# Turning 64x64 blocks in a chunked recurrence: products with an identity in the array's quarters in place of whole transposes

**Profiler page.** One profiled execution on the slowest core, in us unless ns is written; L12 is line 12 of the kernel. 1 busy time (PEld: TensorE's weight loads), 2 busy tenths in 40 slices (PEclk: granted clock), 3 DMA queues, 4 the chain that ended last, 5 costly groups with the idle time before them and its releaser, 6 DMA issues.

```text
span 4034.0 us, 75677 instructions
## 1 busy us (share of the span) xinstructions
PE 3786.6 (94%) x32379; PEld 2908.3 (72%) x32379; DVE 2410.5 (60%) x2842; ACT 1702.4 (42%) x2124; POOL 122.7 (3%) x143
## 2 busy tenths in 40 slices
PE   7988989999998997999999798987999999999999
PEld 5867877888876766876886576445777777777776
DVE  5976765422313865666343434635777777777776
ACT  3246652100112356653002343534665665665664
POOL 0000000000000000000000000000000000000000
PEclk8998999999999998999999899997999999999999
DMA  5440002111122530003222322105899999999997
GB/s 232 157 157 3 4 4 96 61 62 63 57 79 79 203 143 33 4 4 116 94 94 94 113 71 108 53 32 191 311 342 356 343 342 357 345 344 354 347 343 263
DMA packets 113939, 650.76 MB, mean 161 GB/s; under 512 B 14926, under 2 KB 14926, under 8 KB 55952
## 3 DMA queue, kind: packets, MB, share of 16 engines
q1 hardware_dynamic: 101344, 610.54, 40.2%
q0 software_dynamic: 12320, 36.12, 3.3%
HBM read 637.35 MB, written 26.93 MB: 165 GB/s over the span
## 4 chain that ended last, share of the span: by engine, by line
PE 84%; DVE 7%; ACT 6%; issue 1%; DMA 1%; SPq 0%; DVEq 0%; ACTq 0%
PE psum L886 51%; PE psum L1715 18%; PE psum L1741 5%; PE psum L1732 4%; PE psum L1077 2%; DVE work L1892 1%; PE psum L1708 1%; DVE work L2505 1%; ACT work L2986 1%; PE psum L1699 1%; PE psum L1689 1%; ACT work L2990 1%; PE psum L1560 1%; DVE ring_parts L1945 0%; DMA ring<-stream 0%
## 5 line engine op out<-in xcount | busy, mean ns | idle before, releaser
L886 PE MATMUL psum<-ht_parts,ahead_parts 128*128 128x512 f32 (+1 forms) x2224 | 756.7, 355 | 2.7 <-DVE ht_parts L1860 2.0
L886 PE MATMUL psum<-work_parts,ring_parts 128*128 128x512 f32 (+1 forms) x1696 | 609.2, 360 | 0.0
L886 PE MATMUL psum<-work_parts,ahead_parts 128*128 128x512 f32 (+1 forms) x1600 | 564.3, 362 | 18.4 <-ACT work_parts L2818 15.6
L886 PEld LDWEIGHTS psum<-ht_parts,ahead_parts 128*128 128x128 f32 x2224 | 412.3, 188 | 71.7 <-DVE ht_parts L1860 3.4
L886 PE MATMUL psum<-work 64*64 64x64 f32 (+3 forms) x9526 | 372.8, 246 | 59.5 <-ACT work L2990 31.1
L886 PEld LDWEIGHTS psum<-work 64*64 64x64 f32 (+2 forms) x9526 | 276.1, 140 | 144.9 <-issue 93.6
L886 PEld LDWEIGHTS psum<-work_parts,ring_parts 128*128 128x128 f32 x1696 | 322.7, 190 | 52.3 <-issue 1.7
L886 PEld LDWEIGHTS psum<-work_parts,ahead_parts 128*128 128x128 f32 x1600 | 302.5, 190 | 71.2 <-issue 24.0
L1715 PE MATMUL psum<-work_parts 128*128 128x512 f32 x1024 | 273.6, 394 | 0.0
L2630 DVE TENSOR_TENSOR ring_parts<-ring,work_parts 128x2048 fp32r<-128x2048 f32 x97 | 221.8, 2287 | 77.6 <-ACT work_parts L3347 77.6
L3111 ACT ACTIVATE work<-psum 128x512 f32<-128x512 f32 x44 | 26.3, 598 | 548.2 <-PE psum L886 548.2
(11 more groups left out here) (368 smaller groups left out, 6306.1 us busy)
## 6 DMA issues: line engine op xcount, KB each, us to landing
ring<-stream SPq DMA_DIRECT2D x192, 1024.0 KB, 4.8
ring<-w_in SPq DMA_DIRECT2D x192, 1024.0 KB, 6.7
ht<-w_in SPq DMA_DIRECT2D x64, 1024.0 KB, 6.0
ht<-w_out SPq DMA_DIRECT2D x64, 1024.0 KB, 7.3
ring<-w_out SPq DMA_DIRECT2D x64, 1024.0 KB, 7.1
xt<-x_wide SPq DMA_DIRECT2D x8, 391.5 KB, 14.8
xt<-x_wide POOLq DMA_DIRECT2D x1, 3132.0 KB, 10.5
xt_rows<-xt POOLq DMA_DIRECT2D x8, 391.5 KB, 2.7
```

Of the source, the lines that this page charges most:

```text
L886: mm = pe.matmul(*args, **kwargs)
```

**Old kernel.**

| | before |
|---|---|
| time, median of 3 | 4035.81 us |
| profiled execution, span | 4034.0 us |
| TensorE matmul busy | 3786.6 us (94%) |
| VectorE busy | 2410.5 us (60%) |
| ScalarE busy | 1702.4 us (42%) |
| TensorE, share of the chain that ended last | 84% |
| transposes (L1077), share of that chain | 2% |

**Task.**

```python
def wkv_scan(r, k, v, decay, kk, a, s0, reverse, emit):
    xs = tuple(jnp.swapaxes(t, 0, 1) for t in (r, k, v, decay, kk, kk * a))

    def step(s, inp):
        r_t, k_t, v_t, w_t, kk_t, b_t = inp
        sa = -jnp.einsum("bhvk,bhk->bhv", s, kk_t)
        s = (s * w_t[:, :, None, :] + sa[..., None] * b_t[:, :, None, :]
             + v_t[..., None] * k_t[:, :, None, :])
        y = jnp.einsum("bhvk,bhk->bhv", s, r_t) if emit else None
        return s, y

    s_fin, ys = lax.scan(step, s0, xs, reverse=reverse)
    return (jnp.swapaxes(ys, 0, 1) if emit else None), s_fin
```

**Change tried.** Each group of four 128x128 transposes becomes sixteen products of a 64x64 block with a 64x64 identity, spread over the four quarters of the array. The turned blocks then stand in columns 0:256 or 256:512 of two banks rather than in one whole bank, so the banks of t, kt, z, q3 and vb are shared in another way, and three waits (`kept`) are added.

```diff
-                def turned_tiles(bank, src):
-                    dst = psum[:, bank, :].rearrange("p (j k c) -> p j k c", j=2, k=4)
+                def turned_tiles(bank, off, src):
                     for p in range(4):
-                        mm = pe.transpose(dst[:, :, p, :], src.rearrange("p j k c -> p k j c")[:, p].rearrange("p j c -> p (j c)"), ident)
+                        for h in range(2):
+                            for g in range(2):
+                                mm = matmul(psum[hs[g], bank + h, off + 64 * p:off + 64 * p + 64], src[hs[h], g, p, :], id64[hs[h]], start=True, stop=True)
                     return mm
...
-                    quarters("q3", 2 if i else 4, 0, [(keys_of(i), by_head(R_bh[i % 2]))], "into")
+                    quarters("q3", 2 if i else 4, 256 if i else 0, [(keys_of(i), by_head(R_bh[i % 2]))], "into")
...
-                    turned_tiles(4, R_v)
-                    turned_tiles(5, R_bh[i % 2]).then_inc(for_pe["vb"], 1)
+                    turned_tiles(4, 0, R_v)
+                    turned_tiles(4, 256, R_bh[i % 2]).then_inc(for_pe["vb"], 1)
...
-                    turned_tiles(3, R_kh[i % 2]).then_inc(for_pe["kt"], 1)
+                    turned_tiles(2, 256, R_kh[i % 2]).then_inc(for_pe["kt"], 1)
...
                 def x_turned(i, n):
+                    if n == 0 and c0 + i:
+                        kept("z", c0 + i)
+                    if n == 2:
+                        kept("kt", c0 + i + 1)
                     if n == 4 and i + 1 < NCHUNK:
                         kept("q3", c0 + i + 2)
-                    turned_tiles(2, R_x[i % 2]).then_inc(for_pe["t"], 1)
+                    turned_tiles(2, 0, R_x[i % 2]).then_inc(for_pe["t"], 1)
...
                 def last_z(i):
                     kept("w", NL * (c0 + i) + NL)
                     kept("t", NL * (c0 + i) + NL)
+                    if i + 1 < NCHUNK:
+                        kept("q3", c0 + i + 2)
...
-                                mm = matmul(psum[r, 3, 256 * g + 64 * p:256 * g + 64 * p + 64], R_w[r, g, p, :], R_z[i % 2][r, g, p, :], start=True, stop=True)
+                                mm = matmul(psum[r, 2 + g, 256 + 64 * p:256 + 64 * p + 64], R_w[r, g, p, :], R_z[i % 2][r, g, p, :], start=True, stop=True)
...
                 def level(i, n):
                     copied("w", NL * (c0 + i) + n + 1, 0, 0, R_w)
-                    turned_copy("t", NL * (c0 + i) + n + 1, 2, R_z[i % 2])
+                    copied("t", NL * (c0 + i) + n + 1, 2, 0, R_z[i % 2])
```

More of the change, by code:

```diff
@@ L2129, in start_x @@
                     dve.wait_ge(for_pe["q3"], c0 + i + 1)
-                    bank = 2 if i else 4
-                    ps = psum[:, bank:bank + 2, 0:256].rearrange("p r (k c) -> p r k c", k=4)
+                    bank, off = (2, 256) if i else (4, 0)
+                    ps = psum[:, bank:bank + 2, off:off + 256].rearrange("p r (k c) -> p r k c", k=4)
                     dve.copy_predicated(R_x[i % 2], low[:, 0:1].to_broadcast([P, 2, 4, C]), ps).then_inc(read_of["q3"], 1)
@@ L2139, in last_z @@
                     dve.wait_ge(for_pe["z"], c0 + i + 1)
-                    ps = psum[:, 3, :].rearrange("p (g k c) -> p g k c", g=2, k=4)
+                    ps = psum[:, 2:4, 256:512].rearrange("p g (k c) -> p g k c", k=4)
                     dve.copy_predicated(R_z[i % 2], low_z.to_broadcast([P, 2, 4, C]), ps).then_inc(read_of["z"], 1)
@@ L2986, in copied @@
                     fn(dst, psum[:, bank:bank + 2, off:off + 256].rearrange("p g (k c) -> p g k c", k=4), ACT.Copy).then_inc(read_of[name], 1)
-                def turned_copy(name, n, bank, dst):
-                    act.wait_ge(for_pe[name], n)
-                    fn(flat8(dst), psum[:, bank, :].rearrange("p (k c) -> p k c", k=8), ACT.Copy).then_inc(read_of[name], 1)
                 def level(i, n):
                     copied("w", NL * (c0 + i) + n + 1, 0, 0, R_w)
-                    turned_copy("t", NL * (c0 + i) + n + 1, 2, R_z[i % 2])
+                    copied("t", NL * (c0 + i) + n + 1, 2, 0, R_z[i % 2])
                 def values(i):
                     act.wait_ge(for_pe["vb"], c0 + i + 1)
-                    fn(R_vb[i % 2], psum[:, 4:6, :].rearrange("p h (r k) -> p h r k", r=2), ACT.Copy).then_inc(read_of["vb"], 1)
+                    fn(R_vb[i % 2], psum[:, 4:6, :].rearrange("p r (h k) -> p h r k", h=2), ACT.Copy).then_inc(read_of["vb"], 1)
                 def squares_of_conv(first, last):
@@ L3059, in recurrence @@
                         logs_of_conv(3, 4)
-                    turned_copy("kt", c0 + i + 1, 3, R_ktk[i % 2])
+                    copied("kt", c0 + i + 1, 2, 256, R_ktk[i % 2])
                     if i == 0:
```

**Predicted.** The prediction took TensorE to set the recurrence's pace: 1.0 us a chunk gained at five joints, less 0.25 for z and 0.15 for the longer stream, net 0.6 us in 24 chunks, about 15 us, so 4021 us, range 4004 to 4040.

**Effect.** The edit cost 3.0% of the run time.

The change made the kernel slower: 4154.72 us, median of 4 runs, against 4037.72 us before, a ratio of 1.0296 with a 95% interval of 1.0284 to 1.0308. The profiled execution after took 4151.8 us, 117.8 us more than before.

What follows compares the result with a forecast made beforehand.

Steps and rivals of the forecast that it cites:

- the longer stream: TensorE, each chunk of the recurrence: 224 more instruction pairs, a third more, charged at 0.15 us a chunk for unexplained gaps.
- TensorE sets the pace of the recurrence: Recurrence, 46 us of the chain of waits: TensorE's 64x64 products hold 61.5%, whole transposes 14.7%, so its gains should reach the end.
- the joint gets cheaper: TensorE, quarter products followed by a turn: the pair falls from 1.21 us to 0.94 to 1.16, 0.05 to 0.27 less.
- the seven joints: Product-then-turn pairs in each chunk; gains at about two end in waits for ScalarE's copies, five count at 0.2 us each.
- the wait for z: First turn of each chunk must wait until VectorE has read z, a cost of 0.25 us a chunk.
- The case against: Recurrence: one more 1.10 us gap each chunk while copies swallow half the gain, 20 us lost, 4056 us; slower had 0.18.

**Why the prediction was wrong.**

The main cause: TensorE ran out of instructions. A turn was four pairs of weight load and matmul and became 32, in about the same time on the array. With 42 more blocks of 256 instructions to bring, TensorE's gaps without a shown reason rose from 4.2 to 61.1 us in a stretch of 280 us. A chunk went from 22.5 to 27.9 us (247.2 and 307.4 us over eleven chunks), and the two recurrences lost 118.3 us, the whole of the 117.8 us by which the profiled run was longer. The prediction had a term for the longer stream, 0.15 us a chunk; it measured 5.8, and that is the step that failed.

**That TensorE sets the pace of the recurrence** was right, but its share of the chain of waits was taken for time of the array. TensorE's pace had two parts, the array's and that of the instruction stream, and the second was near its limit already. In stretches of 64x64 products without any wait, put into the kernel before, a block of 128 pairs took 2.09 us to run and the next one started 3.46 or 3.73 us after it had started. The kernel before ran 7468 pairs in 240 us of the recurrence, 4.1 us for 128 and about 700 in a chunk of 22.5 us, just above that. The whole transposes, at 0.58 us for four pairs, were part of what left the time for the next block to come. With 224 pairs more in the same 22.5 us it would have been 3.1 us for 128, less than a block needs; measured after the change are 7915 pairs in 240 us, 3.9 us for 128, with the gaps.

**That the joint gets cheaper**, a 64x64 product of 32 instructions followed by a turn by 0.05 to 0.27 us, was right. Such a product and its turn took mostly 1.21 us from start to start before. After the change, counted over both recurrences, 27 could be read with no gap in their midst: 14 took 0.93 to 0.99 us, two about 1.1, seven 1.27 or 1.28 (a value that 16 of 71 had before the change too), and four longer. Where two turns follow each other nothing is won: 64 turning instructions took 1.13 us (566.38 to 567.51), and the eight whole transposes in their place 1.02 us before,

```profile
568.80 1.09 PE L1077 MATMUL psum<-con,work 128*128 128x128 f32 x8
...
569.82 0.69 PE L886 MATMUL psum<-work,xt 64*64 64x64 f32 x32
```

(TensorE's timeline before the change). But what is won only brings TensorE to the end of its block earlier, and the time is handed back as a longer gap. With each turn done by eight transposes of 64 rows by 128 columns, 8 pairs and 0.19 us cheaper than the whole transposes, the kernel was still 1.0025 times as long as before. How many of the seven joints end in a wait for ScalarE, where the prediction took two, no run shows.

**That the wait for z costs 0.25 us a chunk**, the first turn of a chunk being held until VectorE has read the product z, was too much. It is there: after the change the read of z ends at 581.50 us and the first turn starts at 581.55,

```profile
580.76 0.74 DVE L2148 COPY_PREDICATED work<-con,psum 128x512 f32<-128x512 uint32 x1 [1.73 <-PE psum L886]
```

```profile
581.55 0.69 PE L886 MATMUL psum<-con,rs 64*64 64x64 f32 x32
```

(timelines of VectorE and TensorE after the change). But the kernel before with the three added waits alone took 1.0005 times its time (0.9995 to 1.0014), and the wait summed to 1.2 us in 280, 0.1 a chunk.

**That the longer stream costs 0.15 us a chunk** is the term that failed. The gap of 1.10 us in the trace before was seen, called unexplained, and priced as if it grew with the number of instructions. It cost 5.8 us a chunk: 280 us are 10.0 chunks of 27.9 us with 61.1 us of gaps, 6.1 each, and were 12.4 chunks of 22.5 us with 4.2 us, 0.3 each. The chunk grew by 5.5 us (60.2 us over eleven), so about 0.3 us a chunk was won elsewhere, where the prediction counted 0.75 (1.0 less the 0.25 for z). The case against, one more gap of 1.10 us a chunk and 4056 us, named the right mechanism with the wrong size: there were 52 gaps in ten chunks where there had been 9 in twelve, and they were up to 2.0 us long. What would have sized it was in the trace before: the packets of 16 KB in the instruction queue, 225 on its page, started 4.2 us apart on average from 320 to 610 us and never less than 3.28, and a third more instructions in the same time would have needed 3.2 on average.

The Trainium skill, page "Runtime: NRT & Kernel Launch", section "Instruction fetch mechanics", says that the stream of instructions comes in blocks of 16 KiB, 256 instructions, through a DMA queue of the sequencer's own, which fetches the next block while the current one runs; and that crossing a block's boundary is "mostly hidden". The trace agrees on the blocks: 42 packets for 10752 instructions, and gaps 254 to 257 instructions, or several blocks, apart. It agrees that the next block is fetched while the current one runs: in the stretches of 64x64 products the packet started 1.0 to 1.3 us after the block. It does not agree that the crossing is hidden: where 128 pairs ran in 2.09 us, a gap of 1.1 to 1.6 us stood ahead of each block.

That the gaps do not come from the waits or the banks is shown twice more. With the change's waits, banks and places but the weights of a turn taken 64 rows by 128 columns, 16 pairs a turn, they fell to 1.6 us in 280 us, though that form of product took 1.04 us a turn and so kept the kernel at 4115.96 us; with the eight transposes, 8 pairs a turn, the kernel took 4046.81 us, against 4154.72 with the change and 4034.19 before on the chip of these runs. Of the 3.46 us and more that a block takes, 0.9 to 1.4 us are its packet's; what passes in the 1.0 to 1.3 us ahead of it and the 1.3 to 1.5 us behind it stays open.

**What to carry to other kernels.**

Count instructions as well as array time where small products follow each other: divide a stage's time by its pairs of weight load and matmul, and compare what 128 pairs get with the 3.46 to 3.73 us that a block took here; at 3.8 us (6676 pairs in 200 us, with 8 pairs a turn) the gaps had grown already. A gap in the middle of a group without a wait, every 128 matmuls, is the sign of it. There a larger instruction that looks wasteful, such as a whole transpose, can be the one that gives the next block its time.

**What the runs showed that was not expected.**

The form of a turn matters more than its size. Eight products of 64 rows by 128 columns with 64 moving columns, 16 pairs of instructions, took 1.04 us, 65 ns a pair; sixteen of 64x64 in the four quarters, 32 pairs, mostly 0.46 to 0.52 us where no gap cut them apart, 14 to 16 ns a pair; eight transposes of 64 rows by 128 columns, 8 pairs, 0.39 us, 49 ns a pair; four whole transposes 0.58 us, 145 ns a pair. All four do the same turn.

The kernel that was taken for bound by the array was almost as close to the bound of its instructions: from 400 to 600 us the instruction queue moved 50 packets before and 52 after, for 50.6 and 52.1 blocks of TensorE's instructions, while a chunk took a quarter longer.
